# A prompt-and-sample decoder step: the first pass cut into eighths, its norm taken by tokens

## The chip, the cores and the metric

The kernel runs on one core of a Trainium2 chip. The core has five engines with queues of their own: TensorE (PE; its weight loads are PEld), VectorE (DVE), ScalarE (ACT), GpSimd (POOL) and SyncE (SP), which here issues nearly all DMAs. The engines meet only at semaphores, and each works through its queue in order. The metric is the device time of one execution in microseconds, the median of several runs. Beside it there is a profile of one execution.

## The reference, cut to what matters

One layer for 256 prompt tokens and 8 x 8 sample tokens, 320 in all, D = 2048, feed-forward width 5504:

```
mod = silu(c) @ ada_w + ada_b            # 9 vectors of 2048 for the prompt and each of 8 samples
sh1, sc1, gt1, sh2, sc2, gt2, sh3, sc3, gt3 = mod
h = rmsnorm(x) * (1 + sc1) + sh1
x = x + 0.5 * gt1 * ((silu(h @ f1_gate) * (h @ f1_up)) @ f1_down)
h = rmsnorm(x) * (1 + sc2) + sh2
x = x + gt2 * (concat(rg_lru(h), attention(h)) @ w_out)
h = rmsnorm(x) * (1 + sc3) + sh3
x = x + 0.5 * gt3 * ((silu(h @ f2_gate) * (h @ f2_up)) @ f2_down)
y = rmsnorm(x)
```

All is float32. The change concerns the first norm, the first modulation (sh1, sc1) and the first eight blocks of the first gate and up products.

## The kernel before, in words

x lies with D on the partitions, as 16 blocks k of 128 rows by 320 tokens (256 prompt, 64 sample). A weight matrix comes in **units** of 512 KB (128 x 1024 floats), and a unit is split: ScalarE rounds it to `hi` (L1139), VectorE subtracts to `lo` (L1530). A product of a 128x128 weight block with 128x320 of h is three matmuls, hi by h_hi, hi by h_lo and lo by h_hi (`products`, L631 to L633). There are four slots for raw units, four for split ones, and four PSUM banks for sums (`bank`, ACC = 4).

The modulation matrix ada_w comes in **groups** of 4 MB, 512 of its columns each, cut into eight parts of 512 KB (`mod_unit`, L647). There is one set of eight slots, so part n of a group may be loaded when PE has used part n of the group before (`mod_load` waits on `mod_used`). When all eight parts are summed in a PSUM bank, ScalarE copies the sums (`copy_group`), PE turns them (`mod_turn`), VectorE adds them into `mod` (`add_mod`).

**The head.** x_tok (tokens on the partitions) is loaded, PE turns it block by block (`turn_x`, L685), VectorE copies each block to x, ScalarE squares it (L1158), POOL adds the squares, PE sums them over the partitions. In between PE does the 16 parts of groups 0 and 1, which hold shift and scale for blocks 0 to 3 (512 columns of sh1, 512 of sc1). Then VectorE makes `x_first`, h_hi and h_lo of these four blocks.

**The first pass, in quarters.** The first chunk of gate and up (8 blocks of 128 columns of each) is done in four quarters q over the contraction: 4 blocks k of h against 8 units of 4 x 256 (gate and up in turn). PE does unit i of a quarter as two banks; VectorE takes them up into `part` (a copy in quarter 0, L1690; then an addition, L1693). Before units 0, 2, 4 and 6 PE does four parts of a group, so that two groups are used in a quarter, `mod_turn` stands after units 2 and 6. After the second, ScalarE and VectorE make h of the next four blocks (`modulate`: L1566 and L1174, L1575 and L1579), while POOL prepares the sample columns (`samples`).

After the last quarter VectorE multiplies silu(gate) by up and splits it to a_hi and a_lo, and 16 units of the down product follow, with groups 10 to 12 between them (`down_with_groups`). The rest of the kernel is of the same kind and the change doesn't touch it.

**Queues.** All order is written out by hand. SP issues x, groups 0 and 1, units 0 to 3, group 2, units 4 to 7, and from then on half a group and two units in turn (`head_group`, `head_unit`). ScalarE and VectorE split unit u + 4 right after PE has finished unit u: `finished(u)`, `split(u + SPLIT)`. Units 1 to 3 both engines split ahead of the first `take`.

Of the kernel before, what the change touches and what calls it, by code (L numbers as in the profile page):

```python
# [36 lines left out]
P = 128  # L37
D = 2048
# [34 lines left out]
FIRST = 2 * MODS  # L73
QUARTERS = 4
U_F1 = 0
G_F1 = KB
G_D0 = G_F1 + QUARTERS * 2 * CB
# [27 lines left out]
SUM_AT = MODS  # L105
TURN_AT = MODS + 2
WARM_UP, WARM_HEAD = 32, 18
# [3 lines left out]
SUMMED = (0, KB, 2 * KB - 1, 3 * KB - 2)  # L111
# [70 lines left out]
def build(nc, io):  # L182
    ctx = ExitStack()
    with ctx:
# [45 lines left out]
        rms_1 = rms_t = rstd  # L230
        sum_sq, at = carve(at, T)
        sq, at = carve(at, 2, T)
# [5 lines left out]
        x_first, _ = carve(2 * CB * T, Q, SEQ)  # L238
# [83 lines left out]
        c_in, prm_in, ident_in, x_in, tables_in = map(sem, ("c_in", "prm_in", "ident_in", "x_in", "tables_in"))  # L322
# [4 lines left out]
        x_turned = sem("x_turned")  # L327
# [55 lines left out]

        def hi_slot(u):
            return hi[:, u % SPLIT, :]
# [10 lines left out]
        def sample_part(n, k):  # L396

            if n == 0:
                return (k // Q + 1, k + Q) if k % Q == 0 else None
# [4 lines left out]
            return Q + len(starts) * (n - 1) + i + 1, (starts + (KB,))[i + 1]  # L404
# [20 lines left out]
        def _(sp):  # L425
# [92 lines left out]

            def head_group(group, parts):
# [7 lines left out]
            def head_unit(u):  # L527
                if u < QUARTERS * 8:
                    q, i = u // 8, u % 8
                    load(u, None, gate_up[i % 2][:, q * Q:(q + 1) * Q, i // 2 * 2 * P:(i // 2 + 1) * 2 * P], (Q, 2 * P))  # L530
                else:
                    n = u - QUARTERS * 8
                    load(u, None, down_1[:, 0:CB, n * P:(n + 1) * P])

            for t in range(2):
                sp.dma_start(x_tok[:, t, :], io['x_prompt'][0, t * P:(t + 1) * P, :]).then_inc(x_in, 16)
            sp.dma_start(x_tok[0:SAMP, 2, :], io['x_sample'].rearrange("b s n -> (b s) n")).then_inc(x_in, 16)
            head_group(0, range(MODS))
            head_group(1, range(MODS))
            for u in range(4):  # L540
                head_unit(u)
            head_group(2, range(MODS))
            for u in range(4, 8):
                head_unit(u)
            for q in range(QUARTERS):
                u = 8 * q + 8
                for i, (group, first) in enumerate(((3, 0), (3, 4), (4, 0), (4, 4))):
                    head_group(2 * q + group, range(first, first + 4))
                    head_unit(u + 2 * i)
                    head_unit(u + 2 * i + 1)  # L550
            for i, (group, first) in enumerate(((11, 0), (11, 4), (12, 0), (12, 4))):
                head_group(group, range(first, first + 4))
                head_unit(40 + 2 * i)
                head_unit(40 + 2 * i + 1)
# [58 lines left out]
        def _(pe):  # L613
# [21 lines left out]
            def mod_unit(part, group):  # L635
                spare = isinstance(group, int) and group in (32, 35)
                if spare:
                    pe.wait_ge(spare_landed[group == 35], MODS * 16)
                else:
                    pe.wait_ge(mod_landed[part], generation(group) * 16 + 16)  # L640
# [27 lines left out]
            pe.wait_ge(ident_in, 16)  # L668
            pe.wait_ge(c_silu, 1)
            for k in range(KB):  # L670
                last = turn(psum[:, 5, NC_ * k:NC_ * (k + 1)], c_tok[0:NC_, k * P:(k + 1) * P], NC_)
            last.then_inc(c_turned, 1)
# [6 lines left out]
            def turn_x(k):  # L679

                if k >= ACC:
                    pe.wait_ge(dve_freed, k - ACC + 1)
                for t in range(3):
                    end = min(T, (t + 1) * P)
                    last = mm(bank(k)[:, t * P:end], x_tok[:, t, k * P:(k + 1) * P], ident[:, 0:end - t * P], start=True, stop=True)  # L685
                last.then_inc(x_turned, 1)

            def sum_of_squares(n, group=None, between=None):
                if n == 0:
                    pe.wait_ge(summed, KB)  # L690
                    mm(psum[:, B_NORM, 0:T], ones, sum_sq, start=True, stop=True).then_inc(ms_ready, 1)
                else:
                    pe.wait_ge(summed, SUMMED[n] + KB - 1)
                    mm(psum[:, B_NORM, 0:T], ones, sum_sq, start=True, stop=False)
                    for part in range(2):
                        mod_unit(part, group)
                    pe.wait_ge(squared, n * KB + KB)
                    mm(psum[:, B_NORM, 0:T], ones, sq[:, (KB - 1) % 2, :], start=False, stop=True).then_inc(ms_ready, 1)
                    for part in range(2, MODS):
                        mod_unit(part, group)  # L700
                    between()
                    for part in range(MODS - 2):
                        mod_unit(part, group + 1)
                    mod_turn(group)
                    for part in range(MODS - 2, MODS):
                        mod_unit(part, group + 1)


            pe.wait_ge(x_in, 3 * 16)
            pe.wait_ge(blank, 1)  # L710
            for u in range(FIRST):
                if u < MODS:
                    turn_x(2 * u)
                    turn_x(2 * u + 1)
                if u == 0:
                    pe.wait_ge(c_ready, 1)
                mod_unit(u % MODS, u // MODS)
                if u == MODS - 1:
                    turn_parameters()
                if u == SUM_AT:  # L720
                    pe.wait_ge(prm_ready, 1)
                    sum_of_squares(0)
                if u == TURN_AT:
                    mod_turn(0)
            mod_turn(1)
            warm_up(B_PT, WARM_HEAD)

            def quarter_unit(q, i):
                u = 8 * q + i
                g = G_F1 + 2 * u  # L730
                arrive(u, None)
                for m in range(2):
                    free_bank(g + m, None)
                for j in range(Q):
                    k = q * Q + j
                    pe.wait_ge(h_ready, k + 1)
                    for m in range(2):
                        last = products(bank(g + m), u, j, 2 * P, m * P, h_hi[:, k, :], h_lo[:, k, :], j == 0, j == Q - 1)
                last.then_inc(unit_done, 1)

            for q in range(QUARTERS):
                first, second = 2 * q + 2, 2 * q + 3
                for i in range(8):
                    if i % 2 == 0 and (q or i):
                        for n in range(4):
                            mod_unit(i % 4 * 2 + n, first if i < 4 else second)
                    quarter_unit(q, i)
                    if q == 0 and i == 0:
                        for n in range(4):
                            mod_unit(n, first)  # L750
                    if i == 2:
                        mod_turn(first)
                    if i == 6:
                        mod_turn(second)
# [58 lines left out]
            def ffn(u0, g0, h0, a0, freed_before, with_mod):  # L813
# [38 lines left out]
                def down_with_groups(u, g, groups):  # L852
                    per = 8 // len(groups)
                    for n in range(8):
                        group = groups[n // per]
# [9 lines left out]
                        if (n + 1) % per == 0:  # L865
# [20 lines left out]
                if with_mod:  # L886
                    down_with_groups(u0 + CB * 4, G_D0, (10, 11))
                    down_with_groups(u0 + CB * 4 + 8, G_D0 + 8, (12,))
# [227 lines left out]
            pe.wait_ge(squared, 3 * KB + KB)  # L1116
# [8 lines left out]
        def _(act):  # L1125
# [24 lines left out]
            act.dma_start(ident[:, :], io['identity']).then_inc(ident_in, 16)  # L1150
            act.wait_ge(c_in, 32)
            run(c_tok[0:NC_, :], c_tok[0:NC_, :], ACT.Silu).then_inc(c_silu, 1)
            def square(m, n, ready, count):

                act.wait_ge(ready, count)
                if n * KB + m >= 2:
# [6 lines left out]
            def rms(n):  # L1163
                act.wait_ge(ms_ready, n + 1)
# [23 lines left out]
            for k in range(KB):  # L1188
                square(k, 0, dve_freed, k + 1)
            root_table()  # L1190
            copy_group(0)
            act.wait_ge(ms_ready, 1)
            run(rms_1, psum[:, B_NORM, 0:T], ACT.Sqrt, bias=eps, scale=1.0 / D).then_inc(rms_ready, 1)
# [1060 lines left out]
```

## Time and profile before

| | |
|---|---|
| time, median of 3 runs | 2374.1 us (2370.32 to 2376.42) |
| profiled execution, its own time | 2374.11 us |
| its span, first to last instruction | 2372.3 us |
| PE busy | 2354.3 us, 99% |
| VectorE, ScalarE, POOL busy | 1208.1, 836.8, 149.8 us |
| moved by DMA | 481.07 MB, mean 203 GB/s |

The span is what the profile's times are counted in; the profiled execution's own time lies 1.8 us over it. A matmul's end is modelled, so a busy PE may still stand in a short wait; the start times of its instructions tell more. "Idle before" with a releaser is the time an engine stood and what ended it.

### The profile page before, as it was taken

To read this page: it belongs to the slowest core of one execution; us is meant where nothing else is said; L and a number is where in the kernel's file an instruction comes from. 1 tells how busy PE (TensorE), PEld (TensorE's weight loads), DVE (VectorE), ACT (ScalarE), POOL (GpSimd) and SP (SyncE) were. 2 spreads that over 40 slices of the span, in tenths; PEclk is the share of its full clock that TensorE was granted. 3 is DMA by queue.
4 is the path that set the end of the run, shared out by engine and by line. 5 is a ranking of instruction groups with operands and counts; after the bars stand their busy time and mean duration, and the time that the engine had idled before them with its cause. 6 is when DMAs were issued, how large, how long until landed. Compare 5 with 4: busy or idle time off the path is not lost.

```text
span 2372.3 us, 45732 instructions
## 1 busy us (share of the span) xinstructions
PE 2354.3 (99%) x17412; PEld 2269.7 (96%) x17412; DVE 1208.1 (51%) x2096; ACT 836.8 (35%) x1133; POOL 149.8 (6%) x173
## 2 busy tenths in 40 slices
PE   8999999999999999999999999999999999999998
PEld 7888999999999999999999999999999999999998
DVE  4665434434533445457677747454454454456444
ACT  3332222223222233235576634332333233333334
POOL 3000000000000000021131211000000000000003
PEclk9999999999999999999999999999999999999999
DMA  9999998898998857574554465555555555554553
GB/s 335 359 332 348 287 274 264 262 269 266 281 283 259 253 171 220 147 227 148 151 151 117 134 213 167 142 154 147 145 158 143 144 157 141 149 160 145 148 152 106
DMA packets 680258, 481.07 MB, mean 203 GB/s; under 512 B 15349, under 2 KB 603785, under 8 KB 679801
## 3 DMA queue, kind: packets, MB, share of 16 engines
q1 hardware_dynamic: 678080, 473.10, 67.3%
q0 software_dynamic: 1776, 6.26, 0.8%
q8 instruction: 64, 1.05, 0.2%
q10 hardware_dynamic: 306, 0.40, 0.1%
q14 instruction: 32, 0.26, 0.0%
HBM read 476.53 MB, written 5.13 MB: 203 GB/s over the span
## 4 chain that ended last, share of the span: by engine, by line
PE 96%; DVE 0%; DMA 0%; ACT 0%; issue 0%; DVEq 0%; ACTq 0%
PE ps L631 30%; PE ps L632 30%; PE ps L633 30%; PE ps L647 5%; PE ps L617 1%; DMA raw<-in_ffn_w_up 0%; PE ps L1032 0%; PE ps L968 0%; DVE work L2050 0%; PE ps L1011 0%; ACT hi L1139 0%; PE ps L1004 0%; PE ps L1005 0%; PE ps L967 0%; PE ps L1003 0%
## 5 line engine op out<-in xcount | busy, mean ns | idle before, releaser
L631 PE MATMUL ps<-h_hi,hi 128*128 128x320 f32 x3456 | 1076.0, 311 | 2.9 <-DVE h_lo L1983 1.8
L633 PE MATMUL ps<-h_hi,lo 128*128 128x320 f32 x3456 | 1068.6, 309 | 0.0
L632 PE MATMUL ps<-h_lo,hi 128*128 128x320 f32 x3456 | 1068.4, 309 | 0.0
L1139 ACT ACTIVATE hi<-raw 128x1024 fp32r<-128x1024 f32 (+1 forms) x608 | 623.9, 1049 | 980.8 <-PE ps L633 866.4
L1530 DVE TENSOR_TENSOR lo<-raw,hi 128x1024 fp32r<-128x1024 f32 (+1 forms) x608 | 730.5, 1220 | 469.6 <-ACT hi L1139 468.8
L631 PEld LDWEIGHTS ps<-h_hi,hi 128*128 128x128 f32 x3456 | 649.3, 188 | 17.2 <-issue 15.4
L632 PEld LDWEIGHTS ps<-h_lo,hi 128*128 128x128 f32 x3456 | 649.5, 188 | 0.3
L633 PEld LDWEIGHTS ps<-h_hi,lo 128*128 128x128 f32 x3456 | 649.3, 188 | 0.0
L631 PE MATMUL ps<-a_hi,hi 128*128 128x320 f32 x1376 | 426.5, 310 | 0.0
L633 PE MATMUL ps<-a_hi,lo 128*128 128x320 f32 x1376 | 425.2, 309 | 0.0
L632 PE MATMUL ps<-a_lo,hi 128*128 128x320 f32 x1376 | 425.1, 309 | 0.0
L631 PEld LDWEIGHTS ps<-a_hi,hi 128*128 128x128 f32 x1376 | 258.3, 188 | 5.0 <-issue 4.9
L632 PEld LDWEIGHTS ps<-a_lo,hi 128*128 128x128 f32 x1376 | 258.3, 188 | 0.0
L633 PEld LDWEIGHTS ps<-a_hi,lo 128*128 128x128 f32 x1376 | 258.3, 188 | 0.0
L1720 DVE SCALAR_TENSOR_TENSOR x<-ps,mod,x 128x256 f32 (+1 forms) x208 | 100.3, 482 | 225.8 <-PE ps L633 224.9
L1731 DVE SCALAR_TENSOR_TENSOR work<-work,ps 128x320 f32<-128x320 f32 x78 | 38.0, 487 | 288.4 <-ACT work L1227 280.2
L1227 ACT ACTIVATE work<-ps 128x320 f32<-128x320 f32 x78 | 34.0, 438 | 349.2 <-PE ps L633 349.2
L2108 POOL COPY work<-work 128x320 f32<-128x320 f32 x4 | 2.9, 714 | 1288.2 <-ACT work L1158 849.3
L2111 POOL TENSOR_TENSOR work<-work 128x320 f32<-128x320 f32 x57 | 71.6, 1256 | 133.7 <-ACT work L1480 66.9
L647 PE MATMUL ps<-work,c_t 128*32 128x256 f32 x1152 | 69.9, 380 | 0.1
L647 PE MATMUL ps<-mod_raw,c_t 128*32 128x256 f32 x1088 | 68.1, 386 | 2.0 <-ACT work L1145 1.6
L647 PEld LDWEIGHTS ps<-work,c_t 128*32 128x32 f32 x1152 | 36.0, 110 | 24.4 <-issue 2.8
(235 smaller groups left out, 908.1 us busy)
## 6 DMA issues: line engine op xcount, KB each, us to landing
raw<-in_ffn_w_gate SPq DMA_DIRECT2D x172, 512.0 KB, 4.2
raw<-in_ffn_w_up SPq DMA_DIRECT2D x172, 512.0 KB, 5.0
raw<-in_ffn_w_down SPq DMA_DIRECT2D x160, 512.0 KB, 4.8
work<-in_ada_w SPq DMA_DIRECT2D x144, 512.0 KB, 8.1
mod_raw<-in_ada_w SPq DMA_DIRECT2D x136, 512.0 KB, 8.0
raw<-in_w_in SPq DMA_DIRECT2D x56, 512.0 KB, 3.8
raw<-in_w_out SPq DMA_DIRECT2D x32, 512.0 KB, 4.1
raw<-in_ffn_w_down SPq DMA_DIRECT2D x16, 384.0 KB, 3.1
```

The lines of the kernel that those rows point to most:

```text
L617: return nc.tensor.transpose(out, in_, ident[0:n, 0:n])
L631: mm(out, w_hi, r_hi, start=first, stop=False)
L632: mm(out, w_hi, r_lo, start=False, stop=False)
L633: return mm(out, w_lo, r_hi, start=False, stop=last)
L647: last = mm(psum[rows, B_MOD, 0:256], c_t[:, 2 * part + j, :], src[:, j * 512 + h * 256:j * 512 + (h + 1) * 256], start=(part == 0), stop= ...
L1139: run(hi_slot(u)[:, 0:n], raw_slot(u)[:, 0:n], ACT.Copy).then_inc(hi_done, 1)
L1227: run(silu_g[:, step % 2, :], bank(g), ACT.Silu).then_inc(silu_ready, 1)
L1530: v.tensor_tensor(lo_slot(u)[:, 0:n], raw_slot(u)[:, 0:n], hi_slot(u)[:, 0:n], ALU.subtract).then_inc(lo_done, 1)
L1720: v.scalar_tensor_tensor(out=xm[:, 0:SEQ], in0=src[:, 0:SEQ], scalar=gate[:, 0:1], in1=xm[:, 0:SEQ], op0=ALU.mult, op1=ALU.add)
L1731: v.scalar_tensor_tensor(out=prod[:, step % 2, :], in0=silu_g[:, step % 2, :], scalar=0.5, in1=bank(g + 1), op0=ALU.mult, op1=ALU.mult).th ...
L2108: g.tensor_copy(sum_sq, sq[:, 0, :]).then_inc(summed, 1)
L2111: g.tensor_tensor(sum_sq, sum_sq, sq[:, m % 2, :], ALU.add).then_inc(summed, 1)
```

## The change

The first chunk is done in eight passes e over the contraction, with 2 blocks k of h each and 4 units of 2 x 512. PE fills four banks with a unit, as two pairs; `pair_done` tells VectorE of the first pair, and `take_pair` takes each pair up for itself. A unit after the first is worked through bank by bank.

A modulation group 0 to 7 now holds the 256 columns of sh1 and the 256 of sc1 for two blocks, so that one group (group 0) goes before the first product and group e + 1 is used in pass e, all eight parts before unit 2, with `mod_turn` after that unit's first pair. Each part is loaded by two DMAs of 256 KB. SP's order is: identity, x, seven parts of group 0, unit 0, the last part, unit 1, and then each group e + 1 ahead of unit 4e + 2; group 9 stands ahead of unit 33, and the further groups ahead of each fourth unit after it. Group 9 moves into the stage of the down product, which now has four groups in place of three.

ScalarE's and VectorE's work for the next pass's h (`modulate`) stands, on VectorE, between the take of unit 2's first pair and that of its second; on ScalarE, behind `finished` and `split` of i = 2 and ahead of those of i = 3.

The first norm is taken by tokens: ScalarE squares x_tok and sums along the row as each of three tiles lands, root and reciprocal are taken on 128x3, and PE spreads them by a product of ones with three diagonal matrices. x is turned tile by tile, four blocks of 128 tokens to a bank, and moved by VectorE's `move_x`. `lru_constants` moves from the second unit to the stage of the down product.

The diff, cut to its core:

```diff
-G_F1 = KB
-G_D0 = G_F1 + QUARTERS * 2 * CB
+PASSES, E = 8, 2
+G_F1 = 0
+G_D0 = G_F1 + PASSES * 2 * CB
 # SP
             def head_group(group, parts):
-                place = group // 2 + group % 2 * Q if group < 8 else group
                 for n in parts:
-                    mod_load(n, place, group)
+                    if group >= PASSES:
+                        mod_load(n, group, group)
+                        continue
+                    if group:
+                        sp.wait_ge(mod_used, group * MODS + (n + 1 - MODS))
+                    dst = mod_slot(n, group).rearrange("p (k v n) -> p k v n", v=2, n=256)
+                    for k in range(2):
+                        sp.dma_start(dst[:, k], ada_pairs[:, 2 * n + k, 0:2, 256 * group:256 * (group + 1)]).then_inc(mod_landed[n], 16)
...
+            head_group(0, range(MODS - 1))
+            head_unit(0)
+            head_group(0, range(MODS - 1, MODS))
+            for u in range(1, PASSES * 4 + KB):
+                if u < PASSES * 4 and u % 4 == 2:
+                    head_group(u // 4 + 1, range(MODS))
+                if u >= PASSES * 4 and u % 4 == 1:
+                    head_group(9 + (u - PASSES * 4) // 4, range(MODS))
                 head_unit(u)
 # PE
+            def pass_unit(e, i):
+                u = 4 * e + i
+                g = G_F1 + 4 * u
+                arrive(u, None)
...
+                    order = [(j, m) for m in range(4) for j in range(E)]
+                for n, (j, m) in enumerate(order):
+                    k = E * e + j
+                    if u == 0 or m == 0:
+                        pe.wait_ge(h_ready, k + 1)
+                    if j == 0 and m % 2 == 0:
+                        free_bank(g + m + 1, None)
+                    last = products(bank(g + m), u, j, 4 * P, m * P, h_hi[:, k, :], h_lo[:, k, :], j == 0, j == E - 1)
+                    if (j, m) == (E - 1, 1):
+                        last.then_inc(pair_done, 1)
+                        if i == 2:
+                            mod_turn(e + 1)
                 last.then_inc(unit_done, 1)
+            for e in range(PASSES):
+                for i in range(4):
                     if i == 2:
+                        for part in range(MODS):
+                            mod_unit(part, e + 1)
+                    pass_unit(e, i)
...
-                        if n % (per // 2) == 0:
-                            for part in range(4):
-                                mod_unit(n % per // (per // 2) * 4 + part, group)
+                        group = 9 + n // 4
+                        if n % 4 == 1:
+                            for part in range(MODS):
+                                mod_unit(part, group)
 # ScalarE
+            for t in range(3):
+                act.wait_ge(x_in[t], 16)
...
+                run(scrap[t], x_tok[:, t, :].rearrange("p (a n) -> p a n", n=256), ACT.Square,
+                    accum_out=ms_tok[:, t:t + 1]).then_inc(first_squares, 1)
             root_table()
+            act.wait_ge(first_squares, 3)
+            run(rstd_tok, ms_tok, ACT.Sqrt, bias=eps, scale=1.0 / D).then_inc(first_rms, 1)
+            split(0)
             copy_group(0)
...
+            for e in range(PASSES):
+                for i in range(4):
+                    u = 4 * e + i
+                    pairs = 2 * (i // 2)
                     if i == 2:
+                        copy_group(e + 1)
+                    if i == 3 and e < PASSES - 1:
+                        modulate(0, 0, (e + 1) * E, (e + 2) * E)
...
                     finished(u)
                     split(u + SPLIT)
 # VectorE
+            dve.wait_ge(first_rms, 1)
+            v.reciprocal(rstd_tok, rstd_tok).then_inc(first_root, 1)
+            dve.wait_ge(first_root, 1)
+            for t in range(3):
+                v.tensor_scalar(diag[:, t, :], ident[:, :], rstd_tok[:, t:t + 1], None, ALU.mult).then_inc(diag_ready, 1)
+            dve.wait_ge(root_spread, 1)
+            v.tensor_copy(rstd, psum[:, 5, 0:T]).then_inc(rstd_ready, 1)
...
             parameters()
+            split(0)
+            add_pairs(0)
+            scale(0, 1, 0, E, 1)
...
+            for e in range(PASSES):
+                for i in range(4):
+                    take_pair(e, i, 0)
                     if i == 2:
+                        if e < PASSES - 1:
+                            add_pairs(e + 1)
+                            scale(0, 1, (e + 1) * E, E, e + 2)
+                            modulate(0, 1, 0, (e + 1) * E, (e + 2) * E)
+                        else:
+                            add_mod(e + 1)
+                    take_pair(e, i, 1)
+                    split(4 * e + i + SPLIT)
```

## Rows read from the trace of the kernel before

**Rows 1.** The page, parts 1 (busy us), 4 (chain that ended last) and 5.
```profile
PE 2354.3 (99%) x17412; PEld 2269.7 (96%) x17412; DVE 1208.1 (51%) x2096; ACT 836.8 (35%) x1133; POOL 149.8 (6%) x173
...
PE 96%; DVE 0%; DMA 0%; ACT 0%; issue 0%; DVEq 0%; ACTq 0%
...
L1139 ACT ACTIVATE hi<-raw 128x1024 fp32r<-128x1024 f32 (+1 forms) x608 | 623.9, 1049 | 980.8 <-PE ps L633 866.4
```

**Rows 2.** Timeline, all engines, 38 to 47 us: start, duration, engine, line, out<-in.
```profile
38.51 1.91 PE L647 MATMUL ps<-work,c_t 128*32 128x256 f32 x32
...
41.10 1.22 DVE L1655 TENSOR_TENSOR work<-x,work 128x1024 f32<-128x1024 f32 x1
...
42.23 0.19 DVE L1544 TENSOR_TENSOR mod<-ps,prm 128x36 f32<-128x36 f32 x1
...
43.78 1.22 DVE L1530 TENSOR_TENSOR lo<-raw,hi 128x1024 fp32r<-128x1024 f32 x1
...
46.26 0.39 PE L631 MATMUL ps<-h_hi,hi 128*128 128x320 f32 x1 [0.88 <-DVE h_lo L1678]
```

**Rows 3.** Timeline of VectorE in the quarters: taking up a unit's two banks.
```profile
100.35 0.82 DVE L1693 TENSOR_TENSOR work<-ps,work 128x640 f32<-128x640 f32 x1 [3.32 <-PE ps L633]
...
104.09 0.82 DVE L1693 TENSOR_TENSOR work<-ps,work 128x640 f32<-128x640 f32 x1 [1.46 <-issue]
...
109.67 0.82 DVE L1693 TENSOR_TENSOR work<-ps,work 128x640 f32<-128x640 f32 x1 [3.32 <-PE ps L633]
...
137.31 0.82 DVE L1693 TENSOR_TENSOR work<-ps,work 128x640 f32<-128x640 f32 x1 [3.32 <-PE ps L633]
...
196.44 0.82 DVE L1693 TENSOR_TENSOR work<-ps,work 128x640 f32<-128x640 f32 x1 [1.46 <-issue]
```

**Rows 4.** Windows: busy us by engine, PE clock, DMA share, GB/s.
```profile
0.00:24.70 24.70, 21.25 (x160) 18.12 (x160) 6.18 (x11) 6.48 (x9) 12.58 (x27) 0.86 0.95 313
...
15.00:28.00 13.00, 12.82 (x100) 9.49 (x100) 4.74 (x10) 4.48 (x10) 7.63 (x10) 0.76 1.05 387
...
54.00:59.00 5.00, 5.00 (x54) 3.88 (x53) 0.00 (x0) 0.44 (x1) 0.00 (x0) 1.00 1.10 351
...
300.00:400.00 100.00, 100.00 (x816) 93.89 (x809) 38.76 (x52) 27.79 (x34) 1.81 (x2) 1.00 0.91 268
```

**Rows 5.** Timeline of PE: its idle time before, and the releaser, in brackets.
```profile
11.99 1.15 PE L617 MATMUL ps<-ident,work 9*128 9x9 f32 x16 [2.11 <-DMA ident<-in_identity]
...
13.28 1.91 PE L685 MATMUL ps<-ident,work 128*128 128x128 f32 x12
...
62.98 0.44 PE L617 MATMUL ps<-ident,work 128*128 128x128 f32 x2 [1.46 <-ACT work L1145]
```

**Rows 6.** Issue to landing of the unit loads (L430), first 120 us.
```profile
DMA to landing us min/median/max: 4.2/9.3/12.4
```

**Rows 7.** The page, part 6: DMA issues, KB each, us to landing.
```profile
raw<-in_w_in SPq DMA_DIRECT2D x56, 512.0 KB, 3.8
```

**Rows 8.** Timeline of SP's queue, four group loads in a row.
```profile
67.59 2.26 SPq L443 DMA_DIRECT2D work<-in_ada_w  x4
```

**Rows 9.** Timeline of ScalarE and VectorE in modulate, 84 to 92 us.
```profile
85.59 0.42 ACT L1180 ACTIVATE h_hi<-work 128x256 fp32r<-128x256 f32 x1 [0.86 <-POOL work L2134]
...
86.04 0.42 DVE L1575 TENSOR_TENSOR h_lo<-work,h_hi 128x256 fp32r<-128x256 f32 x1 [0.20 <-ACT h_hi L1180]
...
86.50 0.48 DVE L1579 SCALAR_TENSOR_TENSOR h_lo<-work,mod,h_hi 128x256 fp32r<-128x256 f32 x1
```

**Rows 10.** Chain that ended last, in order of time, 45 to 64 us.
```profile
49.63 10.36 DMA raw<-in_ffn_w_up
```

**Rows 11.** Windows, 14 to 22 us (columns as in group 4).
```profile
14.00:22.00 8.00, 7.82 (x48) 5.92 (x47) 2.43 (x5) 1.88 (x4) 3.03 (x4) 0.57 1.05 383
```

**Rows 12.** Timeline of VectorE, last quarter: take, three operations, then split.
```profile
168.69 0.82 DVE L1693 TENSOR_TENSOR work<-ps,work 128x640 f32<-128x640 f32 x1 [1.10 <-issue]
...
171.82 1.22 DVE L1530 TENSOR_TENSOR lo<-raw,hi 128x1024 fp32r<-128x1024 f32 x1
```

More of the change, by code:

```diff
@@ L542, in _ @@
[L542 to L554, printed above, removed]
+                sp.dma_start(x_tok[:, t, :], io['x_prompt'][0, t * P:(t + 1) * P, :]).then_inc(x_in[t], 16)
@@ L683, in turn_x, with spread_root @@
+            def spread_root():
+                pe.wait_ge(diag_ready, 3)
                 for t in range(3):
                     end = min(T, (t + 1) * P)
-                    last = mm(bank(k)[:, t * P:end], x_tok[:, t, k * P:(k + 1) * P], ident[:, 0:end - t * P], start=True, stop=True)
-                last.then_inc(x_turned, 1)
+                    last = mm(psum[:, 5, t * P:end], ones, diag[:, t, 0:end - t * P], start=True, stop=True)
+                last.then_inc(root_spread, 1)
             def sum_of_squares(n, group=None, between=None):
-                if n == 0:
-                    pe.wait_ge(summed, KB)
-                    mm(psum[:, B_NORM, 0:T], ones, sum_sq, start=True, stop=True).then_inc(ms_ready, 1)
-                else:
[L693 to L706, printed above, removed]
@@ L709, in _ @@
[L709 to L724, printed above, removed]
@@ L725, in _ @@
[L725 to L738, printed above, removed]
-                last.then_inc(unit_done, 1)
@@ L741, in _ @@
[L741 to L750, printed above, removed]
+                pe.wait_ge(summed, SUMMED[n] + KB - 1)
@@ new lines, in sum_of_squares @@
+                mm(psum[:, B_NORM, 0:T], ones, sum_sq, start=True, stop=False)
+                for part in range(2):
+                    mod_unit(part, group)
+                pe.wait_ge(squared, (n - 1) * KB + KB)
+                mm(psum[:, B_NORM, 0:T], ones, sq[:, (KB - 1) % 2, :], start=False, stop=True).then_inc(ms_ready, 1)
+                for part in range(2, MODS):
+                    mod_unit(part, group)
+                between()
+                for part in range(MODS - 2):
+                    mod_unit(part, group + 1)
@@ new lines, in sum_of_squares @@
+                mod_turn(group)
+                for part in range(MODS - 2, MODS):
+                    mod_unit(part, group + 1)
+            pe.wait_ge(ident_in, 16)
+            pe.wait_ge(x_in[0], 16)
+            for b in range(4):
+                turn_x(0, b)
+            turn_c()
+            pe.wait_ge(x_in[1], 16)
+            for b in range(4):
+                turn_x(1, b)
+            pe.wait_ge(c_ready, 1)
+            pe.wait_ge(blank, 1)
+            pe.wait_ge(x_in[2], 16)
+            turn_x(2, 0)
@@ new lines, in _ @@
+            mod_unit(0, 0)
+            turn_x(2, 1)
+            mod_unit(1, 0)
+            pe.wait_ge(x_moved, 8)
+            warm_up(B_LAST, WARM_BETWEEN)
+            mod_unit(2, 0)
+            spread_root()
+            mod_unit(3, 0)
+            turn_parameters()
+            for part in range(4, MODS):
+                mod_unit(part, 0)
+                if part < MODS - 1:
+                    warm_up(B_LAST, WARM_BETWEEN)
+            pe.wait_ge(prm_ready, 1)
+            mod_turn(0)
```

306 lines of the change are left out of this document (160 added, 146 removed).

## The prediction

> **What bounds the kernel now.** The page of the profile comes first: TensorE is busy 99% of 2372.3 us and makes up 96% of the chain that ended last [rows 1]. So a change pays only by starting the products earlier or taking work off PE, and costs what it makes PE wait. The timeline of the start shows the first product at 46.26 us [rows 2]. From there the four quarters run to 196.44, where VectorE takes up the last unit: 150.2 us. The VectorE rows that follow PE's units price PE's work [rows 3]: a quarter is 137.31 - 100.35 = 36.96 us; between units 3 and 4 of a quarter lie 5.58 us. Eight units and four such blocks make a quarter, so with 3.74 between units 2 and 3 (one unit and one mod_turn) a unit is 3.52, a turn 0.22 and four mod_units 2.06. PE is thus full in the quarters: 150.2 against 147.8.
>
> The DMA views are second, since the first product waits for bytes: 313 GB/s over the first 24.7 us, or 7.73 MB [rows 4].
>
> **The head: a gain.** What must land ahead of the first product falls from two modulation groups to one. After: x 2.62 MB, small things 0.40, group 0 4.19, unit 0 0.52, together 7.73 MB: at the old rates there by 24.7 us. The groups now come in rows of 1 KB instead of 2 KB. The trace moved 1 KB rows (units of the quarters) at 351 GB/s and 2 KB rows (groups) at 387 [rows 4], so a group takes 11.9 us instead of 10.8; I take 11.9, hence 25.7, and 1.4 until the semaphore tells it: last part of group 0 at 27.1. From there to the first product I use the old chain. From the end of the last mod_units (38.51 + 1.91) to 46.26 are 5.84 us; take off 1.14 for split(0) and 0.85 that add_mod stood behind x_first [rows 2], both now done before; add 0.64 for the last mod_unit and 0.5 since ScalarE's sample copy now ends last: 5.0. First product at 32.1 instead of 46.3, a gain of 14.2.
>
> Cover: squares of three 128x2048 tiles cost some 2.1 us each (twice a 128x1024 pass of 1.05 [rows 1]), the moves of x by tile 0.7 each, table, root, three diagonals and spreading some 4 together. The last x tile lands about 13 (13.28 opens the old turning [rows 5]), so I estimate rstd near 21-22 us; the bytes hide it by 5 us. If that cover were gone, it would cost its excess one to one. I price nothing there, nor the removed squares, sums on POOL and long reciprocal, nor the identity that SP issues first (one issue, inside the 5 us).
>
> **The passes: where it is lost.** PE's work hardly changes: a pass is 4 x 3.52 + 4.0 + 0.22 = 18.3 (eight mod_units in one block save one changeover), eight make 146.4. VectorE takes 64 pairs instead of 32, each 0.82 [rows 3], 26 us more on an engine that is busy 51% [rows 1]; POOL's two sample operations a pass begin with scale_ready and are done before the late unit lands. Nothing for either, in themselves. What changes is who stands behind whom. SP queues group e+2 ahead of unit 4e+6, and a part of group e+2 may be loaded only when PE has used the same part of group e+1, just before unit 2 of pass e. Yet ScalarE needs unit 4e+6 right after unit 2 of pass e: split(4e+6) stands on its queue ahead of modulate for pass e+1. VectorE's modulate waits for that, and behind it stands take_pair(e, 2, 1), which frees two banks that unit 3's second pair needs. Call t0 the moment when PE has used part 0 of group e+1.
>
> - Unit 4e+6 lands at t0 + 0.1 + 2.5 + 11.9 + 1.36 = 15.9. The 2.5 is a load's fixed part: 4.2 less 1.5 of transfer in the quickest unit of the first 120 us, 3.8 less 2.0 at 268 GB/s for w_in [rows 4, 6, 7]; so 1.8 to 2.7. SP isn't the bound: 0.57 an issue [rows 8], 16 make 9.1.
> - Then follow split on ScalarE with its wait 1.15, h_hi of the first block 0.45 (an estimate from the 0.42 of the copy beside it), VectorE's sample subtraction 0.45 behind that copy's start and 0.46 long, h_lo of two blocks 0.5 and 0.4, the take 0.8 [rows 1, 3, 9]: 4.2, and PE goes on at t0 + 20.1.
> - PE wants them at t0 + 3.5 (other seven parts) + 3.52 + 0.22 + 1.76 = 9.0. Idle 11.1.
> - Then 1.76, two units and a mod_unit lead to the next t0: 20.1 + 1.76 + 7.04 + 0.55, so a cycle of 29.4 against 18.3. The next group can't be asked for before the next t0, so no later pass catches up.
>
> Seven passes prepare another: 77.7 us. Pass 0 has a hold of its own: ScalarE and VectorE split units 1 to 3 before VectorE takes any product, and units 2 and 3 now stand behind group 1. Unit 3 lands at 25.7 + 3 x 1.36 + 11.9 + 1.4 = 43.1; two splits and a take give banks at 46.1, PE has stood since 32.1 + 3.5: 10.5. In pass 7 it is unit 33, behind group 9: ScalarE reaches copy_group(8) only at t0 + 17.4, and PE's mod_turn(8), wanted at 5.2, stands 12.3. Sum 100.5.
>
> The trace has this once, in small: a unit issued behind group 2 at 49.63 took 10.36 us to land, and the same chain runs on to PE, which had stood 1.5 us by 62.98 [rows 5, 10].
>
> **The clock.** In the head of before it fell to half (1.2 of 2.4 GHz): from 14 to 22 us its mean is 0.57 [rows 11], so 8 x 0.43 = 3.4 us of full-speed work lost; shortly before, PE had stood idle for 2.1 us [rows 5]. My nine stalls are each five times that. Their price is 0 to 3.4 each; I take 2.5, near the upper end since the idle is longer: 22.5. By the Trainium skill (TensorE: Matmul & The Clock Gate, HAM oscillation) a PE that waits for data between short bursts pays a cold start at every wait; the same page (Part 1) says a ramp is under 1% of a kernel's span and not worth fitting. By the second the sum stays at 2463, by the first at mine; this trace shows one such fall only.
>
> **The second product and the rest.** One group moves into the stage of down products: 4.0 + 0.22. The take of the last pair with its three operations is 3.13 us, two in a row [rows 12]; the first down unit, no longer behind mod_units, waits some 2.4 for a_ready. There, groups come four units ahead (14.1 us of products plus the parts), which covers a landing of 15.9; lru_constants, moved there, hides in it with some 0.6 us to spare, beyond which it would add one to one.
>
> **Sum.** End of passes: 32.1 + 146.4 + 100.5 + 22.5 = 301.5, before 196.4: +105.1. With 4.2 + 2.4: +111.7. The profiled execution took 2374.11 by its own time, which is the median of the runs too: 2374.1 + 111.7 = 2485.8.
>
> **Rivals.**
> - The stalls come but the clock stays full: 2486 - 22.5 = 2463. For it: the gap of 1.5 us before 62.98 left the clock alone. Against: these are 11 us.
> - The groups come as fast as before, at 387 GB/s: nine waits 1.1 shorter, 2476. The page DMA: Bandwidth & Descriptors of the Trainium skill (Specifications) wants only 512 bytes a row for full rate, which leads here; 268 GB/s with 512-byte rows [rows 4] speaks against it.
> - The groups suffer more from short rows, down to those 268 GB/s: 15.6 us a group, nine times 3.7 more, 2519. Against it: 351.
> - Unit 4e+6 is there in time and only the order on VectorE bites: split, modulate and take after unit 2 end at t0 + 11.2, 2.2 late, seven times 15.4, with pass 0's 10.5: 32.1 + 146.4 + 25.9 - 196.4 + 6.6 = +14.6, 2389.
> - Faster: no wait survives at all: 32.1 + 146.4 - 196.4 + 6.6 = -11.3, 2363. It decides at one point: unit 4e+6 must have landed by about t0 + 7, when ScalarE comes to it, yet 4.7 MB lie between, and the issues alone take 9.1 us.
>
> **How the numbers follow.** Forecast 0.57; clock full 0.17; full-rate groups 0.09; slow rows 0.08; order alone 0.05; all hidden 0.04. The likeliest, 2486, is the time. Low end: clock term zero and the fixed part at 1.8, 2486 - 22.5 - 6, so 2457; high end: the slow rows, 2519. That leaves out the last two cases and a part of the slow one. A measurement of this kernel tells some 0.3% (7 us) from no change. Faster only in the last case, 0.04; within 0.3% between the last two, 0.02; slower 0.94.
>
> **What would show it.** In the passes PE idle about 11 us once each pass, in the middle of unit 3, ended by VectorE's take; ScalarE's split waiting for a DMA of raw right ahead of each h_hi; first product near 32; PE clock at half after each stall; DMA near 200 GB/s there; the down stage as dense as before. The forecast is wrong if unit 4e+6 lands early, or if groups take far from 12 us; a first product later than 35 would mean the norm by tokens is not hidden.

## The result, and the profile after

The change makes the kernel slower: 2504.12 us (2501.97 to 2505.64) against 2373.65 (2370.32 to 2376.42) beside it, a ratio of 1.0551 with a 95% interval from 1.0537 to 1.0564. Forecast were 2486 and a range of 2457 to 2519. The profiled execution took 2505.64 us, its span is 2503.7, 131.4 over the span before.

The page of the kernel after, parts 1, 2, 4 and 5, answers to [rows 1]:

```profile
PE 2366.9 (95%) x17400; PEld 2286.7 (91%) x17400; DVE 1233.2 (49%) x2134; ACT 865.5 (35%) x1151; POOL 138.9 (6%) x163
...
PE   8556598999999999999999999999999999999998
...
PEclk8778899999999999999999999999999999999999
...
GB/s 264 185 188 202 193 315 263 268 267 268 275 283 268 268 267 213 197 159 213 136 170 149 112 142 244 120 151 159 143 152 144 152 152 141 147 159 143 152 149 112
...
PE 86%; DMA 1%; DVE 1%; ACT 1%; issue 0%; SPq 0%; DVEq 0%; ACTq 0%
...
L644 PE MATMUL ps<-h_hi,hi 128*128 128x320 f32 x3456 | 1084.2, 314 | 100.8 <-DVE work L1764 74.3
```

PE's busy time has hardly changed (2366.9 us for 2354.3); its share of the chain that ended last has fallen from 96% to 86%. The slices (62.6 us each) say where: the second to the fifth, 63 to 313 us, have PE at half, the clock low and DMA near 190 GB/s. One row of products now has 100.8 us of idle time ahead of it, most of it ended by VectorE's take.

The timeline of PE after, the rows with a long idle time; [rows 5] are its counterpart:

```profile
32.59 0.39 PE L644 MATMUL ps<-h_hi,hi 128*128 128x320 f32 x1
...
46.74 0.61 PE L644 MATMUL ps<-h_hi,hi 128*128 128x320 f32 x1 [10.39 <-DVE work L1761]
...
76.30 0.63 PE L644 MATMUL ps<-h_hi,hi 128*128 128x320 f32 x1 [13.73 <-DVE work L1761]
...
108.49 0.64 PE L644 MATMUL ps<-h_hi,hi 128*128 128x320 f32 x1 [12.08 <-DVE work L1764]
...
300.52 0.69 PE L630 MATMUL ps<-ident,work 128*128 128x128 f32 x2 [12.77 <-ACT work L1176]
...
313.20 0.42 PE L644 MATMUL ps<-a_hi,hi 128*128 128x320 f32 x1 [1.96 <-DVE a_lo L1774]
...
387.85 0.69 PE L630 MATMUL ps<-ident,work 128*128 128x128 f32 x2 [11.46 <-ACT work L1176]
```

Between 108.49 and 300.52 stand five more like it: 12.61, 14.01, 12.18, 12.45 and 11.01. With those at 76.30 and 108.49 the seven make 88.1 us. All the loss lies ahead of 400 us. The end of the passes and the start of group 13, before and after (timelines of PE):

```profile
196.28 1.93 PE L647 MATMUL ps<-mod_raw,c_t 128*32 128x256 f32 x32
...
265.62 1.93 PE L647 MATMUL ps<-mod_raw,c_t 128*32 128x256 f32 x32
```

```profile
308.32 0.31 PE L644 MATMUL ps<-a_hi,hi 128*128 128x320 f32 x1
...
396.60 1.93 PE L660 MATMUL ps<-mod_raw,c_t 128*32 128x256 f32 x32
```

Group 13 begins 131.0 later, and the spans differ by 131.4.

One of the seven, followed through the queues (SP, then ScalarE, then VectorE, from their timelines). PE begins part 0 of group 1 at 53.22; this start is called t0 from here on. The prediction counts from the end of that part, some 0.6 later (SP, which waits for it, begins at 53.91), so its landing at 15.9 is 16.5 in this count, and its 9.0, where PE wants the banks, is 9.6.

```profile
53.91 5.08 SPq L542 DMA_DIRECT2D mod_raw<-in_ada_w  x8
59.05 5.79 SPq L542 DMA_DIRECT2D work<-in_ada_w  x8
64.88 0.60 SPq L441 DMA_DIRECT2D raw<-in_ffn_w_gate  x1
...
72.61 1.06 ACT L1170 ACTIVATE hi<-raw 128x1024 fp32r<-128x1024 f32 x1 [15.29 <-DMA raw<-in_ffn_w_gate]
73.58 0.49 ACT L1204 ACTIVATE h_hi<-work,mod 128x256 fp32r<-128x256 f32 x1
...
74.30 0.29 DVE L1627 TENSOR_TENSOR h_lo<-work,h_hi 128x128 fp32r<-128x128 f32 x1 [12.61 <-ACT h_hi L1210]
...
75.42 0.82 DVE L1761 COPY work<-ps 128x640 f32<-128x640 f32 x1
```

The chain is the forecast one: group 2, then unit 6, then ScalarE's split, which waits 15.29 us for that DMA, h_hi, h_lo, the take, PE. ScalarE starts the split, read here as the unit's landing, at t0 + 19.4; over the seven passes at 18.25 on average (16.7 to 19.7), where the forecast is 16.5 in this count.

Windows of the same stretch (busy us of PE, PEld, VectorE, ScalarE, POOL; PE clock; DMA share; GB/s):

```profile
54.00:58.00 4.00, 4.00 (x64) 2.65 (x56) 1.44 (x2) 0.77 (x2) 0.00 (x0) 1.00 0.54 161
58.00:62.00 4.00, 4.00 (x30) 3.99 (x29) 2.56 (x6) 0.00 (x0) 0.88 (x2) 1.00 0.91 270
62.00:66.00 4.00, 0.56 (x4) 0.30 (x3) 0.00 (x0) 0.00 (x0) 0.00 (x0) 1.00 1.06 350
66.00:74.00 8.00, 0.00 (x0) 0.00 (x0) 0.00 (x0) 1.39 (x3) 0.00 (x0) 0.54 1.07 373
...
76.00:80.00 4.00, 3.70 (x14) 3.70 (x15) 2.14 (x4) 0.10 (x1) 0.00 (x0) 0.50 0.00 0
```

The group starts out of an idle DMA queue at 161 and 270 GB/s; the sum took 351 behind a fixed part of 2.5 us. The clock is at its lower level (0.50) when PE goes on.

### The profile page after: what moved, and what is told of

It is laid out like the page before. It is cut to its first block, busy times and chain, and to the rows that moved or that the text cites. A ratio compares the mean times of both kernels' runs of the same rounds, so it can differ in the third digit from the quotient of the medians.

```text
span 2503.7 us, 45797 instructions
## 1 busy us (share of the span) xinstructions
PE 2366.9 (95%) x17400; PEld 2286.7 (91%) x17400; DVE 1233.2 (49%) x2134; ACT 865.5 (35%) x1151; POOL 138.9 (6%) x163
## 4 chain that ended last, share of the span: by engine, by line
PE 86%; DMA 1%; DVE 1%; ACT 1%; issue 0%; SPq 0%; DVEq 0%; ACTq 0%
PE ps L644 27%; PE ps L646 27%; PE ps L645 27%; PE ps L660 4%; DMA raw<-in_ffn_w_down 1%; PE ps L630 1%; DMA raw<-in_ffn_w_gate 0%; PE ps L1063 0%; ACT hi L1170 0%; SPq L454 0%; PE ps L999 0%; DVE work L2126 0%; PE ps L1042 0%; DVE lo L1569 0%; PE ps L1036 0%
## 5 line engine op out<-in xcount | busy, mean ns | idle before, releaser
L644 PE MATMUL ps<-h_hi,hi 128*128 128x320 f32 x3456 | 1084.2, 314 | 100.8 <-DVE work L1764 74.3
L644 PEld LDWEIGHTS ps<-h_hi,hi 128*128 128x128 f32 x3456 | 656.3, 190 | 113.5 <-DVE work L1764 75.9
L645 PEld LDWEIGHTS ps<-h_lo,hi 128*128 128x128 f32 x3456 | 656.6, 190 | 0.3
L646 PEld LDWEIGHTS ps<-h_hi,lo 128*128 128x128 f32 x3456 | 656.0, 190 | 0.0
L1764 DVE TENSOR_TENSOR work<-ps,work 128x640 f32<-128x640 f32 x56 | 46.0, 821 | 41.1 <-PE ps L646 24.6
L2187 POOL TENSOR_TENSOR work<-work 128x320 f32<-128x320 f32 x42 | 59.1, 1408 | 127.2 <-ACT work L1519 66.5
```

Source lines behind the costliest of these rows:

```text
L644: mm(out, w_hi, r_hi, start=first, stop=False)
L645: mm(out, w_hi, r_lo, start=False, stop=False)
L646: return mm(out, w_lo, r_hi, start=False, stop=last)
L1764: v.tensor_tensor(sums, src, sums, ALU.add).then_inc(dve_freed, 2)
L2187: g.tensor_tensor(sum_sq, sum_sq, sq[:, m % 2, :], ALU.add).then_inc(summed, 1)
```

## The experiments

Each is an edit of the kernel after, timed beside the kernel before. In e4, e5 and e9 groups 0 to 7 bring other columns, so shift and scale of the first norm are not the reference's. "Matmuls" below are single instructions; a product is three of them.

**The unit's place in SP's queue.**

```diff
-                if u < PASSES * 4 and u % 4 == 2:
-                    head_group(u // 4 + 1, range(MODS))
+                if 4 < u <= PASSES * 4 + 1 and u % 4 == 1:
+                    head_group(u // 4, range(MODS))
```

> One edit on SP's queue: groups 1 to 8 stand ahead of unit 4e+5 instead of unit 4e+2, so that three units of each pass go before the group. Theory (the unit that stands behind a group makes the stalls): the seven stalls, 88.1 us in all after the change, fall to what the order on VectorE leaves, some 2.2 each or 15; pass 0's hold falls from 10.4 to about 4; the two holds behind later groups (12.8 at 300.5 and 11.5 at 387.9) stay; the slow clock after the seven goes, some 12. 2504 - 73 - 6 - 12 = 2413. Rival A (the order on VectorE and ScalarE holds PE whatever SP does): within 5 us of 2504. Rival B (the transfer rate is the bound, 6.3 MB a pass at 300 GB/s = 21.0 us against 18.3): 8 x 2.7 more, 2435.

2413.1 us (2411.06 to 2414.35), ratio 1.0171 (1.0154 to 1.0188). Timeline of PE:

```profile
75.00 0.41 PE L644 MATMUL ps<-h_hi,hi 128*128 128x320 f32 x1 [1.97 <-DVE work L1764]
...
205.01 0.69 PE L630 MATMUL ps<-ident,work 128*128 128x128 f32 x2 [12.82 <-ACT work L1176]
...
293.30 0.69 PE L630 MATMUL ps<-ident,work 128*128 128x128 f32 x2 [11.84 <-ACT work L1176]
```

All seven waits are now 1.96 to 1.97 us, a pass takes 20.5, pass 0's hold is 1.16 (expected 4), and the first product behind the wait takes 0.41 us, as at full clock (the mean granted clock from 40 to 200 us is 0.99). 91 of 130 us hang on the place of three units in one queue. Rival A and rival B are out. The two stalls whose unit still stands behind a group are there as before.

**The engines' order alone.**

```diff
 # VectorE, i == 2
+                        take_pair(e, i, 1)
                         if e < PASSES - 1:
                             add_pairs(e + 1)
...
-                    take_pair(e, i, 1)
 # ScalarE
-                    if i == 3 and e < PASSES - 1:
+                    if i == 2 and e < PASSES - 1:
                         modulate(0, 0, (e + 1) * E, (e + 2) * E)
```

> SP's queue as changed; on VectorE take_pair(e, 2, 1) goes ahead of the work for the next pass's h, and on ScalarE that work goes ahead of the split of unit 4e+6. Theory: the stall only moves by half a unit, from the middle of unit 3 to the first pair of the next pass, where take_pair(e, 3, 0) stands behind VectorE's split of the late unit: 0 to 1 us less for each of seven, 2497 to 2504. Rival (the order on VectorE and ScalarE is what holds PE): seven stalls of 12.6 fall to about 2, and the clock stays: about 2415.

2490.78 us (2490.31 to 2492.49), ratio 1.0496 (1.0479 to 1.0514). Timeline of PE:

```profile
105.23 0.61 PE L644 MATMUL ps<-h_hi,hi 128*128 128x320 f32 x1 [9.68 <-DVE work L1764]
```

The rival is out: seven waits of 9.0 to 10.5 remain, with the unit at t0 + 17.9. The expectation was too small all the same, 13 us gained for 0 to 7: PE does half a unit (1.76) more ahead of the wait, and goes on 3.2 us behind the start of the split instead of 3.7. From there to the next t0 it takes 9.7 us instead of 10.8, only 1.1 less.

**What the clock costs.** Small products of ones by ones keep PE busy in the seven stalls; first 44, then 50.

```diff
                     if j == 0 and m % 2 == 0:
+                        if i == 3 and m == 2 and e < PASSES - 1:
+                            warm_up(B_NORM, 44)
                         free_bank(g + m + 1, None)
```

> 44 small products of ones by ones (10.4 us at full clock by the warm-up's rows) into a spare bank, ahead of the second pair of unit 3 in passes 0 to 6, so that PE is busy during the seven stalls; nothing else. Prices the clock. By the trace after the change, products run 0.267 us apart for 3.9 us behind such a stall, instead of 0.147: 1.75 each, 12 in all, so 2492. By the prediction's 2.5 each: 17.5, so 2486.5. If the clock cost nothing: 2504.

> As e3_clock_kept with 50 small products (11.9 us) instead of 44, since with 44 PE still stood 1.1 to 4.2 us and the clock fell in four of the seven passes. Theory: the time from PE's going on to the next t0 falls from 11.0 to 9.2 us in all seven, 13 less, up to 2 of it lost where 11.9 is longer than the stall: 2492. If units land later when PE is kept busy, as with 44 (t0 + 18.7 for 18.25): 0.45 x 7 back, 2495. Rival (the clock costs nothing at the end): 2504.

With 44: 2503.86 us (2496.01 to 2505.92), no gain. PE still stood 1.1 to 4.2 us, and behind the waits of 3.42, 4.21, 3.82 and 3.38 the clock was at its lower level again; behind 3.69, 2.74 and 1.09 it was not. Units also landed later, at t0 + 18.7; with 50 they land at 18.3, so a busy PE isn't shown to be the reason. So this run didn't price what it was made for. With 50: 2493.84 us (2491.44 to 2496.87). In six of seven passes the wait is 1.2 to 2.2 us (in the seventh there is none); only behind the one of 2.2 the clock was low. Windows of two passes, with 44 and with 50:

```profile
111.00:115.00 4.00, 4.00 (x16) 4.00 (x16) 1.94 (x4) 1.06 (x1) 0.00 (x0) 0.50 0.00 0
```

```profile
169.00:173.00 4.00, 4.00 (x28) 3.83 (x28) 3.48 (x5) 1.06 (x1) 0.00 (x0) 1.00 0.00 0
```

PE is busy for 4 us in both; at the lower level it starts 16 matmuls, at the full one 28. From PE's going on to the next t0 it takes 9.16 us at full clock, in the kernel after 10.3 to 11.6: 11.2 us in seven stalls, 1.1 to 2.5 each. The end came 10.3 earlier.

**What makes the unit land late.** Eight transfers with long rows, then sixteen.

```diff
-                    dst = mod_slot(n, group).rearrange("p (k v n) -> p k v n", v=2, n=256)
-                    for k in range(2):
-                        sp.dma_start(dst[:, k], ada_pairs[:, 2 * n + k, 0:2, 256 * group:256 * (group + 1)]).then_inc(mod_landed[n], 16)
+                    dst = mod_slot(n, group).rearrange("p (k n) -> p k n", n=512)
+                    sp.dma_start(dst, ada[:, 2 * n:2 * n + 2, 512 * group:512 * (group + 1)]).then_inc(mod_landed[n], 16)
```

> Groups 0 to 7 loaded as before the change: 8 transfers of 512 KB in rows of 2 KB instead of 16 of 256 KB in rows of 1 KB. It loads other columns, so shift and scale of the first norm are not the reference's; the order of all work is the same. By the prediction's sizing (387 GB/s for 351) unit 4e+6 lands 1.1 us earlier, nine times: 2494. If the 16 issues (10.9 us on SP by the trace after the change) are why the unit lands at t0 + 17 to 18.7 and not 15.9, 8 issues bring it back 2 to 3 us, and 1.1 for the rows: 9 x 3.5, so about 2473. If neither matters: 2504.

> As e4_long_rows (2 KB rows, other columns, so shift and scale of the first norm are not the reference's), but each part still in two transfers of 256 KB. Tells rows from the number of transfers: with long rows and 8 transfers unit 4e+6 landed t0 + 16.5 on average, with short rows and 16 transfers t0 + 18.3. If the rows decide: about 16.5, and 2491. If the number of transfers does: about 18.3, and 2504.

Eight: 2491.28 us (2489.61 to 2492.24). Sixteen: 2497.08 us (2494.64 to 2499.08). ScalarE's split of unit 6 with eight (t0 = 50.95), then with sixteen (t0 = 50.65):

```profile
67.68 1.06 ACT L1169 ACTIVATE hi<-raw 128x1024 fp32r<-128x1024 f32 x1 [12.62 <-DMA raw<-in_ffn_w_gate]
```

```profile
68.35 1.06 ACT L1170 ACTIVATE hi<-raw 128x1024 fp32r<-128x1024 f32 x1 [13.59 <-DMA raw<-in_ffn_w_gate]
```

Group 8, which stands ahead of the unit in the last of the seven passes, comes in eight transfers with long rows in all three kernels (t0 + 16.7, 16.9 and 17.2). The other six passes tell: t0 + 16.4 with eight, 17.1 with sixteen, 18.5 in the kernel after. So short rows cost 1.4 us a group, where the sum had 1.1 (11.9 for 10.8), and the number of transfers 0.7. Pass 0's hold, whose unit stands behind two such groups, falls from 10.39 to 7.65 and 7.67. The Trainium skill (DMA: Bandwidth & Descriptors, Specifications) asks for no more than 512 bytes a row for full rate; rows of 1 KB against 2 KB do not agree with it here, by those 1.4 us in a group. By the prediction's formula, in this count, the unit behind eight long-row transfers would land at 0.6 + 0.1 + 2.5 + 10.8 + 1.36 = 15.4; the other 1.1 are in every form. Windows of the first 12 us from SP's first issue, third pass: the kernel after, sixteen long-row transfers, eight:

```profile
120.82:124.82 4.00, 4.00 (x63) 2.64 (x56) 1.52 (x2) 0.85 (x2) 0.00 (x0) 1.00 0.65 183
124.82:128.82 4.00, 4.00 (x30) 3.99 (x29) 2.51 (x6) 0.00 (x0) 0.88 (x2) 1.00 0.95 298
128.82:132.82 4.00, 0.67 (x5) 0.40 (x3) 0.00 (x0) 0.00 (x0) 0.00 (x0) 0.83 1.07 362
```

```profile
115.66:119.66 4.00, 4.00 (x63) 2.64 (x56) 1.51 (x2) 0.85 (x2) 0.00 (x0) 1.00 0.70 195
119.66:123.66 4.00, 4.00 (x30) 3.99 (x29) 2.51 (x6) 0.00 (x0) 0.88 (x2) 1.00 1.02 360
123.66:127.66 4.00, 0.65 (x5) 0.39 (x3) 0.00 (x0) 0.00 (x0) 0.00 (x0) 1.00 1.05 400
```

```profile
112.62:116.62 4.00, 4.00 (x63) 2.64 (x56) 1.51 (x2) 0.85 (x2) 0.00 (x0) 1.00 0.72 219
116.62:120.62 4.00, 4.00 (x30) 3.99 (x29) 2.51 (x6) 0.00 (x0) 0.88 (x2) 1.00 1.05 398
120.62:124.62 4.00, 0.65 (x5) 0.38 (x3) 0.00 (x0) 0.00 (x0) 0.00 (x0) 1.00 1.06 389
```

The first 4 us are slow in every form; the second 4 are slow with sixteen transfers, and slowest with short rows. Why is not shown. The issues are not the cause: between e5 and e4, with the same rows, SP issues the unit at t0 + 9.4 and 5.3, and it lands only 0.7 earlier.

**The stall that was not forecast**, 11.46 us at 387.85. ScalarE in the kernel after, the split of unit 48 and the copy behind it:

```profile
386.47 1.06 ACT L1170 ACTIVATE hi<-raw 128x1024 fp32r<-128x1024 f32 x1 [13.80 <-DMA raw<-in_ffn_w_gate]
387.43 0.37 ACT L1176 ACTIVATE work<-ps 128x256 f32<-128x256 f32 x1
```

```diff
-                        if n % 4 == 1:
+                        if n in (1, 5, 9):
                             copy_group(9 + n // 4)
...
                         finished(u0 + CB * 4 + n)
+                        if n == 12:
+                            copy_group(12)
                         split(u0 + CB * 4 + n + SPLIT)
```

> One edit on ScalarE: copy_group(12) goes ahead of the split of unit 48 instead of behind it; nothing else. Theory for the stall of 11.46 us that ends at 387.85 (mod_turn of group 12 waits for that copy, the copy for unit 48, which stands behind group 13 in SP's queue): PE then does three more down units, 10.6 us, while the unit comes, and the stall falls to 1 to 3: 2494. Rival (the bytes of groups 12 and 13 are what is late, the order is not): the stall only moves, 2504.

2497.77 us (2495.66 to 2499.34), 6.4 less. PE now waits once, later and for VectorE's split (timeline of PE: 390.49, idle 5.64, ended by `lo`): ScalarE is done with the copy at 370.8 and then waits 15.07 for unit 48. The order on ScalarE gives back half; the other half is the unit behind group 13.

**All of it.** SP's queue by halves of a group, VectorE and ScalarE in the order that the passes want, the down groups moved apart:

```diff
+LOAD_AT = {4: (1, 0), 5: (1, 4), 36: (9, 0), 38: (9, 4), 40: (10, 0), 42: (10, 4),
+           43: (11, 0), 44: (11, 4), 46: (12, 0), 47: (12, 4)}
+for _g in range(2, 9):
+    LOAD_AT[4 * _g] = (_g, 0)
+    LOAD_AT[4 * _g + 2] = (_g, 4)
+USE_AT = {1: 9, 5: 10, 8: 11, 11: 12}
 # ScalarE: modulate at i == 2, as in e2_take_first
 # VectorE, unit 2: normed, take_pair(e, 2, 1), lo_part; unit 3: take_pair(e, 3, 0), split(4e+6)
```

> SP asks for each group by halves with two units between them, unit 4e+4 and 4e+6 behind the first and second half; VectorE takes unit 2's second pair between the two halves of the work for the next h and puts the split of unit 4e+6 behind the first take of unit 3; ScalarE does its part of h ahead of that split; in the stage of down products groups 9 to 12 are used before units 1, 5, 8 and 11 and asked for by halves. Theory: no stall over 2 us is left, a pass takes 18.3 to 18.6, passes end near 182, and the earlier first product (14 us) shows at last: 2363, to 2370 with small waits of a few tenths a pass. Rival A: the engines' order still leaves 2 us a pass: 2378. Rival B: bytes bound the passes (6.3 MB at 300 GB/s, 21.0 us): 2384.

2372.44 us (2370.47 to 2372.98), ratio 0.9996 (0.9987 to 1.0005): the whole loss is gone, and nothing is gained; the expected 2363 to 2370 are missed. What each of its edits gives of the 41 us beyond e1_units_first isn't separated. Timeline of PE, the first product and the one wait over 1 us in the passes, and two windows:

```profile
32.49 0.38 PE L649 MATMUL ps<-h_hi,hi 128*128 128x320 f32 x1
...
37.41 0.39 PE L649 MATMUL ps<-h_hi,hi 128*128 128x320 f32 x1 [1.16 <-DVE work L1766]
```

```profile
32.00:187.00 155.00, 152.24 (x1319) 133.02 (x1317) 116.24 (x169) 50.69 (x70) 6.17 (x14) 1.00 1.05 347
187.00:263.00 76.00, 72.08 (x631) 62.84 (x630) 35.05 (x89) 18.50 (x21) 0.00 (x0) 0.98 1.03 334
```

There is also one of 1.98 at 189.10 for a_lo. The same stretch before:

```profile
46.00:197.00 151.00, 149.15 (x1312) 129.65 (x1316) 95.10 (x149) 50.86 (x65) 6.41 (x9) 1.00 1.02 348
197.00:266.00 69.00, 69.00 (x582) 62.50 (x578) 34.60 (x70) 17.99 (x20) 0.00 (x0) 1.00 1.01 317
```

The first product is 13.8 us earlier than before, group 13 begins at 263.09, before at 265.62: 2.5 are left. In between PE is busy 224.3 us (before, from 46 to 266: 218.2) and stands 6.7 (before 1.9). So 6.2 of the 13.8 went to work and 4.8 to waits. Of the work, some 3.5 are the group that before was done in the head and now stands among the products, and some 1.5 are clock: behind the wait of 1.98 it is at its lower level for about 3 us (0.98 over 76 us). Two runs on the waits:

> e6_all with groups 0 to 7 loaded as in e4_long_rows (8 transfers of 512 KB, 2 KB rows, other columns, so shift and scale of the first norm are not the reference's). In e6_all the DMA engines are busy without a break to 263 us, where 89.3 MB have come, as many as before the change by 266. Theory (bytes bound what the earlier first product can give): eight groups some 1.1 us shorter each take away the waits for parts (0.75 + 0.67 + 0.52 + 0.76) and start the first product up to 1 us earlier: 2368 to 2370. Rival (PE's own work is the bound and the queue has slack): 2372.

> e6_all with group 9 used ahead of down unit 0 instead of unit 1, so that PE does it in the 1.98 us that it waits for a_lo, and groups 9 and 10 asked for one unit earlier. Theory (bytes bound it): the wait for a_lo turns into one for the group's parts, 2372. Rival (the wait for a_lo is lost time of its own): 2370.

2369.82 us (2368.6 to 2372.38), ratio 0.999 (0.9981 to 0.9999), and 2374.1 us (2372.54 to 2375.37), ratio 1.0007 (0.9998 to 1.0016). With long rows the end lies where the theory wanted it, but the interval overlaps that of e6_all, and the profiled execution, the longest of the eleven (2372.38), doesn't show how: its first product is at 33.21 and group 13 at 263.30, no earlier than with short rows. Of the four waits for parts one is gone; the other three (0.74, 0.42, 0.74) are for groups past 7, whose rows are long in both kernels. PE stands 1.0 less than in e6_all from 187 to 263 us, but the clock is low for longer:

```profile
187.00:263.00 76.00, 73.12 (x629) 63.20 (x630) 33.83 (x87) 18.24 (x21) 0.00 (x0) 0.96 1.01 326
```

With group 9 a unit earlier, the 1.98 for a_lo turn into three waits of 0.72 to 0.73 for the group's parts, as the theory had it. So bytes are late there (in e10_all_at_0); that they bound the whole stretch is not shown.

## Why the prediction was right, and where its sizes were off

The mechanism was right; the forecast is 18 us short. By its own terms, from first product to the end of PE's passes (32.59 to 308.32, before 46.26 to 196.28):

- First product 32.1: 32.59. The norm by tokens is hidden: VectorE has 1/rms at 23.93 us, while ScalarE copies group 0's sums only at 28.98. Two errors nearly cancel: group 0's last part runs at 28.28 where the sum has 27.1, and from there it takes 4.3 instead of 5.0.
- Seven stalls of 11.1, 77.7: measured 88.1, 12.6 each. This is the step that was mis-sized. The unit lands at t0 + 18.25 instead of 16.5 (15.9 in the prediction's count), 12.3 us over seven passes; PE wants the banks at 9.35 instead of 9.6, 1.8 more; the way from the landing to PE takes 3.7 instead of 4.2, which gives 3.6 back. In the six passes with short rows the landing is some 2 late: 1.1 are there in every form, 0.7 are the sixteen transfers, and the rows cost 0.3 more than the sum had. The term that was too small is the fixed part of 2.5, taken from single units. As an estimate from the windows of six passes, if bytes come in the order asked for: the last byte of the unit comes 16.0 us after SP's first issue, where 4.7 MB at the later 363 GB/s take 13.0; so 3.0 go at the start, and 1.8 more behind the last byte (in e4_long_rows 1.8 and 1.8, at 387). The sum also priced short rows nine times, but groups 8 and 9 have long ones, 2.2 too much.
- Pass 0's hold 10.5 and pass 7's 12.3: 10.39 and 12.77.
- The clock 9 x 2.5 = 22.5: 11.2 in the seven. By counting matmuls 0.267 us apart instead of 0.147, pass 0's costs some 2.6 and pass 7's some 1.9: 15.7 in all. It is no zero, as e7_clock_kept_50 shows, but nearer the middle of its bounds than the upper end where I took it. Stalls five times as long cost 1.1 to 2.6 each, not more than the 3.4 at most in the old head. By the Trainium skill (TensorE: Matmul & The Clock Gate, HAM oscillation) a PE that waits for data between bursts pays a cold start at each wait: these nine stalls of 10.4 to 14.0 us agree, the seven waits of 1.96 in e1_units_first do not pay it. The same page (Part 1) holds a ramp for under 1% of a span: nine of them are 0.6% here (15.7 of 2504), small as it says, and yet twice what this kernel's measurement tells.
- Passes of 18.3: 18.55 with no stall (e6_all), 2 us in eight. A small part is arithmetic: the three equations from [rows 3] give 3.58 a unit, 0.16 a turn and 2.00 a block, not 3.52, 0.22 and 2.06.

So the passes end 112.0 us later, forecast 105.1: stalls and holds +10.7, clock -6.8, pass work +2.0, the first product +0.5, and 0.5 not attributed. That it is within 7 us is in part luck: the clock taken too high hides two thirds of what the stalls were taken too low.

**The second step that failed** is that groups four units ahead cover a landing in the stage of down products. It looked at the groups and not at the first unit behind the last one: unit 48 stands behind group 13 on SP, ScalarE's split of it ahead of copy_group(12), and PE waits 11.46 for that group's turn. That is pass 7's mechanism once more. From the end of the passes to group 13 PE took 88.3 us, before 69.3: 19.0 more, forecast 6.6, so 12.4 of the miss lie here. The stall is most of it, and the clock behind it is at its lower level once more (0.50 from 387.8 to 389.8), some 1.2 us. The a_ready wait (1.96 for 2.4) was right, lru_constants is hidden.

The rival "order alone" had the price right, 1.97 for 2.2, but its 2389 needs the units in time in pass 7 and in the down stage too; with only the seven passes cured it is 2413. The rival "faster" named the right point: with the units in time the stalls go. Its 2363 is not reached. The rival "slow rows", which is the upper end of the range, took 268 GB/s from [rows 4] as the rate of 512-byte rows; in that row the DMA engines are busy 0.91 of the time for 1.10 in the row of 351, and the DMA view of 300 to 400 us has slices of 2.5 us that move next to nothing, so it is no rate of a full queue.

## What to carry to other kernels

On a DMA queue that is worked through in order, look at what each small urgent load stands behind: a big load that waits for a slot passes its own wait on to every engine that needs the small one, and here three loads moved up in one queue were worth 91 of 130 us. When the slot comes free only one step before the load behind it is wanted, no later step can catch up, so the loss comes back each pass. And an earlier start is worth only what it doesn't push into the dense part: 13.8 us at the first product were 2.5 at the end of the stage.

## What the runs showed of the hardware

- A group that starts on an idle queue came slowly at first. Over the six passes with short rows: 129 to 194 GB/s in the first 4 us, 238 to 314 in the next, then 320 to 366. With eight long-row transfers (e4_long_rows): 173 to 221, then 359 to 399. The rows before, 351 and 387, were from queues that were already full [rows 4].
- An idle time of PE of 1.96 us, seven times in e1_units_first, left the clock at full level. The wait for a_lo, 1.96 to 1.99 us in ten runs, left it full in seven and was followed by the lower level in three (e1_units_first, e6_all, e9_all_long_rows). With 2.2 (e7_clock_kept_50) and 3.38, 3.42, 3.82 and 4.21 (e3_clock_kept) it was at half afterwards, with 2.74 and 3.69 (e3_clock_kept) not. The length of the wait alone doesn't decide it.
- Cutting the issues of a group from 16 to 8 with the same rows (e5_long_rows_16, e4_long_rows) brought the unit behind it 4.1 us earlier to the queue and 0.7 us earlier to memory.
